# A hybrid attention and expert step: differential attention moved from a stage of its own to beside the projection tiles

### What does this kernel compute?

```python
def diff_attn_block(q, k, v, q_pos, k_pos, k_valid, lam):          # 4 heads, two maps of 64 features each
    kk = k.reshape(k.shape[:3] + (2, HEAD_DIM))
    s = jnp.einsum('bqhmd,bkhmd->bhmqk', q, kk).astype(jnp.float32) * (HEAD_DIM ** -0.5)
    mask = (chunk_index(k_pos)[None, :] <= chunk_index(q_pos)[:, None]) & k_valid[None, :]
    p = jax.nn.softmax(jnp.where(mask, s, NEG_BIG), axis=-1)
    w = p[:, :, 0] - lam * p[:, :, 1]
    return jnp.einsum('bhqk,bkhe->bqhe', w.astype(v.dtype), v)

def stick_block(q, k, v, q_pos, k_pos, k_valid):                   # 8 heads of 64 features
    z = jnp.einsum('bqhd,bkhd->bhqk', q, k).astype(jnp.float32) * (HEAD_DIM ** -0.5)
    mask = (k_pos[None, :] < q_pos[:, None]) & k_valid[None, :]
    log_1m = jnp.where(mask, jax.nn.log_sigmoid(-z), 0.0)
    after = lax.cumsum(log_1m, axis=3, reverse=True) - log_1m
    a = jnp.where(mask, jnp.exp(jax.nn.log_sigmoid(z) + after), 0.0)
    return jnp.einsum('bhqk,bkhd->bqhd', a.astype(v.dtype), v)

# layer: qkv = rms_norm(x) @ w_qkv; rotary on the differential q and k only
#        x += concat(rms_norm(a_out) * (1 - lam_init), rms_norm(b_out)) @ w_o    (norms per head)
#        x += peer(rms_norm(x))     (product keys, 16384 experts);   y = rms_norm(x)
```

### What was edited?

The projection's tiles come in another order (q, k and v of one differential head after the other), and from tile 4 on the 16 steps of the differential heads are issued inside the tiles, at fixed matmuls of each tile: transposes and values of the step before and scores of this one. Steps are four a head in place of five: the two shortest query blocks are one step, and the sample block holds both maps on 128 partitions. From tile 4 on, the projection writes to one pair of PSUM banks in place of two pairs in turn. The rotation leaves TensorE and VectorE: four DMA copies a tile bring the partner rows to a buffer, and GpSimd multiplies and adds. The norms of the differential heads are done beside the tiles, those of the first three stick-breaking chunks within the stick-breaking loop, and the last chunk's beside the first output tile. The buffers of the differential and stick-breaking heads take the place of the input `xh`, which is loaded a second time before the residual addition. Stores of the key and value outputs go by tile through the SP queue.

```diff
-QKV_TILES = list(range(12)) + list(range(20, 24)) + list(range(16, 20)) + list(range(12, 16))
-ROPE_LAG = 2
...
+QKV_TILES = [0, 4, 8, 1, 5, 9, 2, 6, 10, 3, 7, 11, 20, 21, 22, 23, 16, 12, 17, 13, 18, 14, 19, 15]
+ROPED = [w for w in QKV_TILES if w < 8]
+SAMPLED = [w for w in QKV_TILES if w // 4 in (1, 2, 4, 5)]
+V_COLS = {3: 0, 7: 1, 11: 2, 15: 3, 16: 4, 17: 5, 19: 6, 20: 7}
+
...
-NM_JOBS = [(4, 0), (5, 1), (6, 5), (7, 6), (0, 10), (1, 15), (2, 16), (3, NA)]
-NM_ORDER = [c for c, _ in NM_JOBS]
...
+A_AT = 4
+NA = 4 * AH
+A_SUB = [[(0, 0, 144), (1, 144, 272)], [(2, 0, 400)], [(3, 0, 528)], [(4, 0, T)]]
+A_MAIN = [3, 3, 4, 4]
+A_MAPS = [4, 2, 2, 1]
+
...
+            def move_out(p):
+
+                w = QKV_TILES[p]
+                if w // 4 == 3:
+                    return
+                sp.wait_ge(free_qkv, evicted(w))
+                if w < 8:
+                    sp.wait_ge(rtmp_clear, 1)
+                    if ROPED.index(w):
+                        sp.wait_ge(rope_done, ROPED.index(w))
+                    for r in (0, HD):
+                        sp.dma_start(rtmp[r:r + 8, :], qkv[r + 8:r + 16, w, :]).then_inc(rot_in, 16)
+                        sp.dma_start(rtmp[r + 8:r + 16, :], qkv[r:r + 8, w, :]).then_inc(rot_in, 16)
...
+            for n in range(1, N_QKV + 2):
+                load_tile(n)
+                if n >= 4:
+                    move_out(n - 4)
+            load_tile(N_QKV + 2)
+            sp.wait_ge(b_lo, N_BU)
+            for c in range(4):
+                sp.dma_start(xh[:, c], x_t[:, c]).then_inc(x_in[c], 16)
+            sp.wait_ge(b_av, N_BU)
...
+            for w in QKV_TILES:
+                c = w % 4
+                pool.wait_ge(free_qkv, evicted(w))
+                if w < 8:
+                    k = ROPED.index(w)
+                    pool.wait_ge(rot_in, 64 * k + 64)
+                    nc.gpsimd.tensor_tensor(qkv[:, w, :], qkv[:, w, :], tab[:, 0, :], MULT).then_inc(rope_step, 1)
+                    nc.gpsimd.tensor_tensor(rtmp[:], rtmp[:], tab[:, 1, :], MULT).then_inc(rope_step, 1)
+                    pool.wait_ge(rope_step, 2 * k + 2)
+                    nc.gpsimd.tensor_tensor(qkv[:, w, :], qkv[:, w, :], rtmp[:], ADD).then_inc(rope_done, 1)
+                    if w >= 4:
...
-            def rotate(k):
-
-                pe.wait_ge(free_qkv, 4 + 2 * (k + 1))
-                if k >= 1:
-                    pe.wait_ge(rope_step, k)
-                nc.tensor.matmul(ps[:, 4, 0:512], rot, qkv[:, k, 0:512], start=True, stop=True)
-                nc.tensor.matmul(ps[:, 5, 0:T - 512], rot, qkv[:, k, 512:T],
-                                 start=True, stop=True).then_inc(rot_done, 1)
...
+            def a_scores(s):
+
+                h, kind = s // 4, s % 4
+                if s == 0:
+                    pe.wait_ge(free_qkv, 8)
+                else:
+                    pe.wait_ge(a_prob, a_maps(s))
...
+                for i, o, w in A_SUB[kind]:
+                    for b0 in range(0, w, 512):
+                        n = min(512, w - b0)
+                        for m in range(2):
+                            r = slice(HD * m, HD * m + HD)
+                            if kind < 3:
+                                dst = ps[:, 2 + 2 * m + b0 // 512, o:o + n]
+                                q, k = qkv[r, h, N_META + P * i:N_META + P * (i + 1)], qkv[r, 4 + h, b0:b0 + n]
+                            else:
+                                dst = ps[r, 2 + b0 // 512, 0:n]
+                                q, k = qkv[r, h, KP:T], k_cache[r, h, b0:b0 + n]
+                            mm = nc.tensor.matmul(dst, q, k, start=True, stop=True)
+                            if (i, b0 + n) == (A_SUB[kind][-1][0], w):
+                                mm.then_inc(a_s, 1)
...
+            def a_turn(s):
+
+                kind, main = s % 4, A_MAIN[s % 4]
+                pe.wait_ge(a_w, s + 1)
...
+                if kind == 3:
+                    for kt in range(5):
+                        r = P if kt < 4 else T - 4 * P
+                        mm = nc.tensor.matmul(ps[0:r, 6, HD * kt:HD * kt + HD], p_a[:, 0, P * kt:P * kt + r], w_two[:],
+                                              start=True, stop=True)
+                else:
+                    b = 0
+                    for _, o, w in A_SUB[kind]:
+                        for kt in range(w // P):
+                            nc.tensor.transpose(ps[:, 6, P * b:P * b + P], p_a[:, 0, o + P * kt:o + P * kt + P], ident)
+                            b += 1
+                    for t, (_, o, w) in enumerate(A_SUB[kind]):
+                        mm = nc.tensor.transpose(ps[0:N_META, 7, P * t:P * t + P], p_a[:, 0, o + w - N_META:o + w], ident)
+                mm.then_inc(a_t, 1)
...
+            def a_values(s):
+
+                h, kind, main = s // 4, s % 4, A_MAIN[s % 4]
+                cols = slice(P * h, P * h + P)
+                pe.wait_ge(a_wt, s + 1)
+                pe.wait_ge(vt_taken, 2 * h + 2)
+                if kind == 3:
...
+                        mm = nc.tensor.matmul(ps[:, 7, 256:256 + HD], v, wt_a[0:r, kt, 0:HD], start=(kt == 0), stop=(kt == 4))
+                else:
+                    b = 0
+                    for t, (_, _, w) in enumerate(A_SUB[kind]):
+                        o, n = 256 + P * t, w // P
+                        for kt in range(n):
+                            nc.tensor.matmul(ps[:, 7, o:o + P], v_nat[:, kt, cols], wt_a[:, b, :], start=(kt == 0), stop=False)
+                            b += 1
+                        mm = nc.tensor.matmul(ps[:, 7, o:o + P], v_nat[0:N_META, n, cols], wt_a[0:N_META, main + t, :],
+                                              start=False, stop=True)
+                mm.then_inc(a_o, 1)
...
+            def means(c, bank, tail):
+
+                pe.wait_ge(nm_sq, c + 1)
+                for b, o, n in ((bank, 0, 512), (tail, 512, TQ - 512)):
+                    if c < AH:
+                        mm = nc.tensor.matmul(ps[:, b, 0:n], ones, qkv[:, c, o:o + n], start=True, stop=True)
...
+                mm.then_inc(nm_sum, 1)
...
+            def b_means(c, half):
+
+                if half == 0:
+                    pe.wait_ge(nm_sq, c + 1)
+                else:
+                    pe.wait_ge(nm_ln, 2 * c + 1)
+                o = HQ * half
+                for r in (0, HD):
+                    mm = nc.tensor.matmul(ps[r:r + HD, 7, HD:HD + HQ], ones[r:r + HD, 0:HD], qkv[r:r + HD, c, o:o + HQ],
+                                          start=True, stop=True)
+                mm.then_inc(nm_sum, 1)
...
+            def projection(n):
+
+                def ready(h):
+                    if n >= 2:
+                        pe.wait_ge(free_qkv, 2 * (n - (2 if n < 5 else 1)) + h + 1)
+
+                def beside(i):
+                    if n == 1 and i == 23:
+                        stat("n1", sq_sum1, T).then_inc(norm_sems["n1"]["sum"], 1)
+                    if i == 3 and 0 <= n - A_AT - 1 < NA:
+                        a_turn(n - A_AT - 1)
+                    if i == 10 and 0 <= n - A_AT < NA:
+                        a_scores(n - A_AT)
+                    if i in (16, 42) and n in V_COLS:
+                        turn_values(n, V_COLS[n], i // 42)
+                    if i == 28 and 0 <= n - A_AT - 1 < NA:
+                        a_values(n - A_AT - 1)
+                    for c in range(AH):
+                        if i == 22 and n == mean_tile(c):
+                            pe.wait_ge(vt_taken, 2 * len([m for m in V_COLS if m <= n]) - (n in V_COLS))
+                            pe.wait_ge(a_wt, min(NA, 4 * c + 5))
+                            means(c, 5, 6)
...
+                tile(n, n % 2, 2 * (n % 2) if n < A_AT else 0, m0_hi, m0_lo, 0, HT, ready,
+                     chunk=split_of("n1") if n == 0 else None, beside=beside)
...
-            pe.wait_ge(a_prob, 2 * NA)
-            for last in (False, True):
+            pe.wait_ge(b_prob, N_BU)
+            for chunks in (range(KC - 2), range(KC - 2, KC - 1), range(KC - 1, KC)):
+                last = KC - 1 in chunks
+                if KC - 2 in chunks:
+                    means(KC - 1, 4, 5)
                 for h in range(2):
                     pe.wait_ge(free_wo, h + 1)
-                    for j in range(KC - 1, KC) if last else range(KC - 1):
-                        pe.wait_ge(nm_lo, j + 1)
-                        kc, cols = NM_ORDER[j], slice(h * HQ, (h + 1) * HQ)
-                        for n, (w, x) in enumerate(((w_hi, m0_hi), (w_hi, m0_lo), (w_lo, m0_hi))):
+                    for kc in chunks:
+                        pe.wait_ge(nm_lo, kc + 1)
+                        cols = slice(h * HQ, (h + 1) * HQ)
+                        for n, (w, x) in enumerate(((w_hi, wo_hi), (w_hi, wo_lo), (w_lo, wo_hi))):
                             mm = nc.tensor.matmul(ps[:, h, 0:HQ], w[:, 0, kc, :], x[:, kc, cols],
```

(187 more changed lines are left out.)

529 lines of the change are left out of this document (196 added, 333 removed).

### What does the profiler show before the change?

One profiled execution on the slowest core, in us unless ns is written; L12 is line 12 of the kernel. 1 busy time (PEld: TensorE's weight loads), 2 busy tenths in 40 slices (PEclk: granted clock), 3 DMA queues, 4 the chain that ended last, 5 costly groups with the idle time before them and its releaser, 6 DMA issues.

```text
span 1814.5 us, 26232 instructions
## 1 busy us (share of the span) xinstructions
PE 1735.5 (96%) x9675; PEld 1493.0 (82%) x9675; DVE 1398.3 (77%) x2678; ACT 764.8 (42%) x1539; POOL 650.6 (36%) x409
## 2 busy tenths in 40 slices
PE   6999998899999999999999999979999999999996
PEld 6999875589998899999999999976676766676764
DVE  4433465745778898999999999777878787788797
ACT  3112575634444434343788888432222222222223
POOL 1110000000000255554222455555666565666572
PEclk8999997989999999999999999999999999999998
DMA  6133100012223799999788899999999999999996
GB/s 224 60 134 124 59 1 1 1 50 71 70 81 124 268 357 355 358 346 337 263 279 297 313 373 360 389 363 375 375 401 379 400 400 381 401 385 392 400 383 211
DMA packets 153598, 478.21 MB, mean 264 GB/s; under 512 B 14896, under 2 KB 53808, under 8 KB 149888
## 3 DMA queue, kind: packets, MB, share of 16 engines
q1 hardware_dynamic: 96112, 264.62, 39.6%
q0 software_dynamic: 56928, 208.28, 31.1%
q10 hardware_dynamic: 432, 3.64, 0.5%
HBM read 419.47 MB, written 56.75 MB: 262 GB/s over the span
## 4 chain that ended last, share of the span: by engine, by line
PE 73%; DVE 17%; DMA 4%; ACT 2%; issue 2%; SPq 0%; POOL 0%; ACTq 0%; DVEq 0%
PE ps L1030 20%; PE ps L1008 17%; PE ps L642 11%; PE ps L1039 8%; PE ps L945 5%; PE ps L996 4%; DVE ring L1753 3%; DVE w_lo L1363 3%; DMA g_in<-gates_scattered 2%; PE ps L726 2%; DVE hot L1734 1%; DMA raw<-w_tiles 1%; DMA ring<-u_rows,idx_b 1%; PE ps L872 1%; DVE stat L1504 1%
## 5 line engine op out<-in xcount | busy, mean ns | idle before, releaser
L1008 PE MATMUL ps<-md_hi,w_hi 128*128 128x384 f32 x1024 | 357.4, 349 | 20.6 <-DVE w_lo L1363 20.4
L1008 PE MATMUL ps<-md_hi,w_lo 128*128 128x384 f32 x1024 | 345.3, 337 | 0.0
L1008 PE MATMUL ps<-md_lo,w_hi 128*128 128x384 f32 x1024 | 345.2, 337 | 0.0
L622 POOL DMA_INDIRECT ring<-u_rows,idx_a x128 | 199.2, 1556 | 364.3 <-DVE dots L1753 250.9
L622 POOL DMA_INDIRECT ring<-v_rows,idx_a x128 | 223.3, 1745 | 139.1 <-DVE acc L1763 107.8
L1363 DVE TENSOR_TENSOR w_lo<-raw,w_hi 128x1024 fp32r<-128x1024 f32 x176 | 215.2, 1223 | 60.1 <-ACT w_hi L1289 40.0
L1753 DVE CUSTOM_DVE_ANT_0 ring<-ring,x_n 128x1024 f32<-128x1024 f32 x192 | 229.9, 1221 | 9.8 <-DMA ring<-u_rows,idx_b 8.0
L1763 DVE SCALAR_TENSOR_TENSOR acc<-ring,actg,acc 128x1024 f32<-128x1024 f32 x188 | 234.5, 1280 | 0.0
L1008 PEld LDWEIGHTS ps<-md_hi,w_hi 128*128 128x128 f32 x1024 | 194.0, 190 | 27.9 <-DVE w_lo L1363 26.9
L1030 PE MATMUL ps<-w_hi,p_hi 128*128 128x512 f32 x576 | 193.0, 416 | 8.9 <-DVE w_lo L1821 8.6
L1008 PEld LDWEIGHTS ps<-md_lo,w_hi 128*128 128x128 f32 x1024 | 194.2, 190 | 0.0
(11 more groups left out here) (263 smaller groups left out, 3231.8 us busy)
## 6 DMA issues: line engine op xcount, KB each, us to landing
raw<-w_tiles SPq DMA_DIRECT2D x176, 512.0 KB, 5.8
v_buf<-v_rows SPq DMA_DIRECT2D x128, 512.0 KB, 11.1
gates_scattered<-g_st SPq DMA_DIRECT2D x24, 1024.0 KB, 6.7
g_in<-gates_scattered SPq DMA_DIRECT2D x32, 768.0 KB, 15.5
activated<-act_st SPq DMA_DIRECT2D x112, 192.0 KB, 4.7
act_in<-activated SPq DMA_DIRECT2D x28, 768.0 KB, 12.7
kv_t<-qkv ACTq DMA_DIRECT2D x3, 1184.0 KB, 4.6
xh<-x_t SPq DMA_DIRECT2D x8, 296.0 KB, 6.0
```

The costliest lines, as they stand in the source:

```text
L622: pool.indirect_dma_start(ring[slot][:], None, u_rows if table == "u" else v_rows, bass.IndirectOffsetOnAxis(ap=idx, axis=0)).then_inc(gat ...
L1008: mm = nc.tensor.matmul(ps[:, slot, 0:ND], w[:, slot, kc, :], x[:, kc, :], start=(kc == 0 and j == 0), stop=(kc == KC - 1 and j == 2))
```

### What were the times without the change?

| | before |
|---|---|
| time, median of 3 runs | 1823.68 us (1814.35 to 1826.97) |
| the profiled execution, its own time | 1816.33 us |
| its span in the profile | 1814.5 us |
| mean granted TensorE clock | 0.977 of full speed |
| busy in the span: PE, PEld, DVE, ACT, POOL | 96%, 82%, 77%, 42%, 36% |
| in the chain that ended last: PE, DVE, DMA, ACT | 73%, 17%, 4%, 2% |

### Faster or slower?

The edit saved 1.6% of the run time.

The changed kernel takes 1793.45 us (median of 4 runs, 1788.96 to 1796.33) against 1824.97 us for the kernel before in the same runs: the ratio is 0.9839, 95% interval 0.9801 to 0.9878, or 31.5 us less.

The account below looks back on a forecast made before the run. Projection bound by TensorE, differential stage by hand-overs between engines; -97 + 61 - 9 + 6 + 5 = -34 us, so 1823.7 - 34 = 1790 us, 8 times in 10 between 1769 and 1812 us.

Parts of the forecast that it names:

- The stage is bound by hand-overs, 97 us on the path.: Differential stage: waiting between engines and a granted clock of 0.80 set its length; removing it saves 97 us.
- TensorE's work comes back in full, 61 us, less 9 us for the rotation.: Projection tiles: differential products add 61 us, nothing hidden; the rotation's products leaving TensorE save 9 us.
- VectorE and ScalarE have room; 0.3 us of waiting a tile, 5 us.: Projection tiles: maxima and exponentials take under 3 us each per tile of some 9 us; waiting over 16 tiles adds 5 us.
- Means and norms inside the stick-breaking loop, 6 us more.: Stick-breaking loop: PE is already busy 76 of 80 us, so the chunks' means and norms add 6 us.
- The end is much as before.: Before the output projection: the last norm's chain remains, much as after the last differential head; no term in the sum.
- The rival: Projection tiles: transposes wait for VectorE's weighted difference; 3 us more a step, 48 us, about 1838 us; slower by over 1%: 0.08.

### Why was the prediction right, and what was off in it?

The prediction was 1790 us, 34 us less; measured were 1793.45 us, 31.5 us less. The main cause is that a stage is gone in which TensorE stood for 15 us and worked at a mean granted clock (the share of its full speed that the throttle lets it have) of 0.81, and that its work came back at a much smaller price beside projection tiles, which keep TensorE busy: the differential stage's 99.4 us went away, and the projection grew by 63.5 us, of which 16.1 us are GpSimd's rotation; with that out of the way the projection grew by only 47.4 us, though it took all the differential heads' scores, transposes and values. The projection's numbers are counted behind its first 116 products, which are the same in all kernels and took 23.4, 25.0 or 26.5 us at granted clocks of 1.00, 0.93 and 0.86. Point by point:

**The stage is bound by hand-overs, 97 us on the path.** Right that the passing from engine to engine set its length, and shown by a run: taking each maximum twice on VectorE in the kernel before lengthened that stage from 99.4 to 116.9 us, and the granted clock of TensorE in it fell from 0.81 to 0.65 of the full 2.4 GHz. The clock is the second half of the same cause, and a larger one than the words "bound by hand-overs" say: TensorE stood idle for 14.9 us of the stage, and for 15.2 us with the maxima doubled, so the added 17.5 us appeared as slower products and not as more waiting. How much of the 99.4 us is the clock and how much the waiting is not separated by these runs: a head took 18.9 us of the stage at a clock of 1.00 and 24.2 us at 0.79, but other head norms ran beside the two.

**TensorE's work comes back in full, 61 us, less 9 us for the rotation.** The mechanism is right, the size somewhat high. Issuing the scores, transposes and values twice in the changed kernel lengthened its projection by 43.2 us, so this work is not hidden in any room between the steps; and the projection without GpSimd's arithmetic is 47.4 us longer than before, where the prediction had 52. The 61 us came from TensorE's busy time, whose ends are modelled, times a mean clock, and that overstates these short products: in the changed kernel their busy time adds up to 58.5 us by line, at nearly full clock, and issuing them once more cost 43.2 us (some 47 us with the waits that became shorter). It is not that there are fewer of them: the stage had 340 of these products, and issuing them twice added 360.

**VectorE and ScalarE have room; 0.3 us of waiting a tile, 5 us.** This term of the sum was mis-sized: it measured 16.1 us. With the three GpSimd operations of the rotation cut from 592 to 8 columns, and nothing else changed, the projection behind its first 116 products fell from 224.4 to 208.3 us and the whole time by 15.4 us. The prediction counted VectorE's busy time by its durations in the kernel before, where GpSimd did 11.7 us of arithmetic in that stretch and none while VectorE worked on the differential steps. In the changed kernel GpSimd does three operations of about 1.5 us for each of eight tiles, and beside them VectorE's operations on SBUF wait their turn: a 144-column weighting takes 1.45 us there and 0.28 us alone. The weighted difference is then late, TensorE stands for 2.5 and 1.8 us in front of its transposes and 2.0 us behind a copy of ScalarE's that came late for the same reason; it also stands 5.2 us for a small copy in GpSimd's queue behind the rotation of a key tile. These waits are 11.5 us; behind two of them the granted clock was 0.68 and 0.83 over 10 us, where it was 1.00 with the rotation cut. What the queue costs and what the turns with VectorE cost were not tried apart. The Trainium skill, "SBUF — State Buffer", section "Who interferes with whom", says that VectorE and GpSimd share one pair of SBUF ports, held by one of them for a whole instruction, and that VectorE comes in for it with two SBUF inputs or in its two-port modes. The trace agrees: operations of 144 and of 272 columns end 0.10 to 0.15 us behind GpSimd's beside them, after 1.45 and 1.44 us.

**Means and norms inside the stick-breaking loop, 6 us more.** The mechanism is right, and the size near. The loop took 97.4 us in the changed kernel and 84.0 us in the profile of the kernel before; but the same loop, untouched, took 93.0 us in the kernel with the doubled maxima. That was at a granted clock of 0.89, as in the changed kernel (0.89), against 1.00 in the profile of before. At like clock the norms cost 97.4 - 93.0 = 4.4 us, and 9.0 us of the 13.4 are the clock, which the change did not bring. It would also explain why the two profiles differ by less than the medians: the profiled execution of before, 1816.33 us, is 8.6 us below its kernel's median and had the loop at full clock. With 9.0 us more it would lie at the median; that the other executions of before had the slower loop is argued from this, not shown.

**The end is much as before.** Off by 4.8 us: the output projection took 57.3 us in place of 52.5. The last head norm, whose means (1.2 us) now stand in the first output tile, is followed by a wait of 3.2 us for its fp32r parts.

With these sizes the sum reads -99.4 + 47.4 + 16.1 + 4.4 + 4.8 = -26.7 us at like clock, against 31.5 us measured (22 to 36 us by the interval). TensorE's work was put some 5 us too high and the waiting 11 us too low, in opposite directions; that the predicted time came within 3.5 us of the measured one, nearer than its parts, is luck. Some 5 us of the 31.5 the sum leaves open.

The rival, that each tile stands until the chain of scores, maximum, exponential and difference has passed, did not come about: TensorE is busy without a gap from 40 us to the end of the projection once GpSimd's arithmetic is out of the way. It is not far off, though: doubling the maxima in the changed kernel, 14.3 us more work of VectorE, lengthened the projection by 3.8 us behind its start and the whole time by 10 us.

### What carries over to other kernels?

A stage whose engines wait for each other is worth about its length less the work of the engine that bounds its neighbour: here 99.4 us came back as 47.4 us, before the price of the rotation on GpSimd. A modelled busy time overstates that work where the products are short (58.5 us by line against some 47 us), so price it by issuing it twice where that can be tried, and look for the engine that has moved in beside the steps: work put on GpSimd is not free while VectorE works on SBUF, and what stands behind it in GpSimd's queue waits too. Compare stages at like granted clock before a difference is put down to the change: here the clock alone made 9.0 us in one loop and up to 3.1 us in 116 untouched products.

### What did the runs show of the hardware?

GpSimd's and VectorE's operations delayed each other in both directions: a weighted difference of 528 columns took 2.01 us beside a rotation and 0.77 us without, and a GpSimd copy of 64 columns took 1.16 us beside VectorE's 1.2 us split of a weight tile and 0.24 us otherwise.

The clock in the stick-breaking loop was not expected to differ. Windows of 5 us at its start in the kernel after:

```profile
260.00:265.00 5.00, 4.36 (x45) 3.11 (x44) 1.56 (x6) 3.41 (x14) 0.00 (x0) 1.00 0.00 0
265.00:270.00 5.00, 3.29 (x26) 3.06 (x26) 4.16 (x14) 3.09 (x10) 0.00 (x0) 0.87 0.00 0
270.00:275.00 5.00, 5.00 (x19) 3.50 (x19) 2.58 (x6) 2.43 (x7) 0.00 (x0) 0.50 0.01 3
...
290.00:295.00 5.00, 5.00 (x32) 3.36 (x30) 0.81 (x4) 2.93 (x7) 0.00 (x0) 1.00 0.01 3
```

TensorE had waited 1.76 us for VectorE at 264 us, its clock fell to 0.50 (1.2 GHz) at about 269 us and was back at 1.00 (2.4 GHz) by 290 us, though it was busy all the while from 270 us on. The kernel before waited 1.81 us at the same place and kept 1.00 in its profiled execution; five of the six profiles of these kernels show the fall. What decides it stays open.
